# Joins on VectorE alone, up weights' low parts on GpSimd, conv taps read from PSUM

### What does this kernel compute?

```python
x = x + rmsnorm(y, norm_mix_post)            # y: the mixer's out projection
h = rmsnorm(x, norm_xa_pre)
q = (h @ w_q).reshape(b, s, 4, 256)          # k, v from the memory, made earlier
o = einsum('bhsm,bmhd->bshd', softmax(q k^T / 16), v)
x = x + rmsnorm(o @ w_o, norm_xa_post)
h = rmsnorm(x, norm_ffn_pre)
z = causal_dwconv(h @ w_up, conv_w, conv_b)  # 3 taps for each channel; 2 x 2816 channels
g, up = split(z, 2)
y = (gelu(g) * up) @ w_down
x = x + rmsnorm(y, norm_ffn_post)
```

### What was edited?

Seven edits, all behind the mixer:

1. DVE makes all eight tiles of a join. With it goes the low part of the third unit behind the join, after tile 3. POOL waits until all of `h_lo` is there before it adds the squares.
2. `first_three` takes the place of `first_two`: the third unit's tiles run two at a time from k = 4 on, and `average_again` stands directly behind. The query stage is reordered: weights' parts, `floor`, `factor_root` and `factor_invert` stand elsewhere between the queries, and `turn_factor` ahead of `score(0)`.
3. `inverse` and the eight restoring products are moved: for J1 behind the third head's read and the last softmax, for J2 to up unit 35 and behind POOL's last low part. `J2.evict` waits for the restored tiles one by one; in the down stage each output does too.
4. `table(f)` applies a function to one column, into a buffer that nothing reads, ahead of the first exponent, the J2 root, the first gelu and the last root.
5. In the up stage `even` works in place in PSUM, z is gone, the taps run one unit behind `even` and read PSUM; the last up tap, `gate` and `rest` use PSUM banks 4 and 7. PE waits for the taps, not `even`, of the unit six before. ACT casts the weights four units ahead behind `base`.
6. POOL makes all 40 low parts of up units 4 to 43.
7. DVE makes the first two down low parts at up units 42 and 43.

The diff, cut to its core:

```diff
+    def join(self, dve, k):
+        self.nc.vector.tensor_tensor(self.x[:, k], self.x[:, k], self.root_of, ALU.mult).then_inc(self.stretched, 1)
+        dve.wait_ge(self.stretched, k + 1)
+        self.nc.vector.tensor_tensor(self.y[:, k], self.x[:, k], self.y[:, k], ALU.add).then_inc(self.joined, 1)
...
+    def on_vector(self, dve, W, upto):
         dve.wait_ge(self.rooted, 1)
         dve.wait_ge(self.copied, KD)
...
+        for k in range(KD + 1):
+            if k < KD:
+                self.join(dve, k)
+            if k >= 1:
+                self.rest(dve, k - 1)
+            if k == 3:
+                W.lo(dve, upto)
+
+    def invert(self, dve):
         self.nc.vector.reciprocal(self.inverse, self.root_of).then_inc(self.inverted, 1)
 
...
     def on_pool(self, pool):
-        pool.wait_ge(self.rooted, 1)
-        pool.wait_ge(self.copied, KD)
...
-        self.nc.gpsimd.tensor_tensor(self.square_of, self.root_of, self.root_of, ALU.mult).then_inc(self.root_squared, 1)
+        pool.wait_ge(self.h_lo, KD)
         for k in range(0, KD, 2):
             pool.wait_ge(self.again, k + 2)
             self.nc.gpsimd.tensor_tensor(self.sq[:, k], self.sq[:, k], self.sq[:, k + 1], ALU.add).then_inc(self.paired, 1)
+        pool.wait_ge(self.rooted, 1)
+        self.nc.gpsimd.tensor_tensor(self.square_of, self.root_of, self.root_of, ALU.mult).then_inc(self.root_squared, 1)
+
+    def restore(self, pool):
         pool.wait_ge(self.inverted, 1)
-        pool.wait_ge(self.joined[0], len(self.mine[0]))
+        pool.wait_ge(self.joined, KD)
         for k in range(KD):
             self.nc.gpsimd.tensor_tensor(self.x[:, k], self.y[:, k], self.inverse, ALU.mult).then_inc(self.restored, 1)
...
+        def gate_bank(i):
+            return PS[:, (4, 7)[i % 2], 0:OWN]
...
+                def table(function):
+
+                    nc.scalar.activation(first[:, :], C["eps"][:, :], function)
...
                 J1.root(act)
+                W.hi(act, QUERY + 3)
                 J1.cast(act)
...
+                W.hi(act, QUERY + 4)
                 query(0)
                 query(1)
+                J1.factor_root(act)
                 query(2)
-                J1.factor_root(act)
+                W.hi(act, QUERY + 6)
+                table(ACT.Exp)
                 query(3)
+                W.hi(act, QUERY + 7)
+                exponent(0)
...
-                W.hi(act, BACK + 3)
+                table(ACT.Sqrt)
...
                 J2.root(act)
+                W.hi(act, UP + 3)
...
-                    nc.scalar.activation(ah[:, i], c[:, i % 2, 1], ACT.Copy).then_inc(a_hi, 1)
-
-                W.hi(act, UP + 4)
+                    nc.scalar.activation(ah[:, i], gate_bank(i), ACT.Copy).then_inc(a_hi, 1)
...
+                W.hi(act, UP + 5)
                 J2.factor_root(act)
...
+                W.hi(act, UP + 6)
+                table(ACT.Gelu_apprx_tanh)
+                for u in range(U):
+                    i, half = u // 2, u % 2
+                    if not half:
                         if i >= 2:
-                            act.wait_ge(gated if half == 0 else a_lo, i - 1)
-                        nc.scalar.activation(c[:, i % 2, half], z[:, i % 2, half, HALO:], ACT.Identity,
-                                             scale=column(C, "ffn_cw", HALO * 2 * FT + half * FT + i),
-                                             bias=column(C, "ffn_cb", half * FT + i)).then_inc(based, 1)
+                            cast(i - 2)
                         if i >= 1:
-                            (cast if half else gelu)(i - 1)
+                            gelu(i - 1)
+                    base(u)
+                    W.hi(act, UP + u + 5)
...
+                cast(FT - 2)
                 gelu(FT - 1)
+                table(ACT.Sqrt)
                 cast(FT - 1)
                 for n in range(KD):
                     W.hi(act, DOWN + 2 * n + 4)
                     act.wait_ge(W.used, DOWN + 2 * n + 2)
                     nc.scalar.activation(sq[:, n, own], down_bank(n), ACT.Square).then_inc(squared, 1)
                 act.wait_ge(averaged, 1)
+                act.wait_ge(J2.restored, KD)
...
                 for n in range(KD):
+                    W.lo(dve, OUT + n + 3)
                     J1.evict(dve, PS[:, n % 2, 0:T], n)
-                    W.lo(dve, OUT + n + 3)
                 dve.wait_ge(x_in, 16)
-                J1.on_vector(dve)
...
+                W.lo(dve, QUERY + 4)
+                J1.floor(dve, PS[:, 6])
                 query(0)
                 query(1)
+                J1.factor_invert(dve)
                 query(2)
-                J1.floor(dve, PS[:, 6])
...
                 read(1)
+                J1.invert(dve)
                 peaks(3)
+                W.lo(dve, BACK + 2)
...
                 for n in range(KD):
-                    if n == 0:
-                        dve.wait_ge(J1.restored, KD)
+                    dve.wait_ge(J1.restored, n + 1)
+                    W.lo(dve, BACK + n + 3)
                     J2.evict(dve, PS[:, n % 2, 0:T], n)
-                    W.lo(dve, min(BACK + n + 3, UP + 2))
...
+                J2.on_vector(dve, W, UP + 3)
...
                 def even(u):
+                    dve.wait_ge(W.used, UP + u + 1)
+                    nc.vector.tensor_tensor(up_bank(u), up_bank(u), J2.factor, ALU.mult).then_inc(zed, 1)
...
                     i, half = u // 2, u % 2
-                    dve.wait_ge(W.used, UP + u + 1)
-                    nc.vector.tensor_tensor(z[:, i % 2, half], up_bank(u), J2.factor, ALU.mult).then_inc(zed, 1)
...
+                        to = gate_bank(i) if half and j == HALO - 1 else c[:, i % 2, half]
+                        nc.vector.scalar_tensor_tensor(out=to, in0=up_bank(u)[:, j:j + OWN],
                                                        scalar=column(C, "ffn_cw", j * 2 * FT + half * FT + i),
                                                        in1=c[:, i % 2, half], op0=ALU.mult, op1=ALU.add).then_inc(done, 1)
...
-                    nc.vector.tensor_tensor(c[:, i % 2, 1], c[:, i % 2, 1], c[:, i % 2, 0], ALU.mult).then_inc(gated, 1)
+                    nc.vector.tensor_tensor(gate_bank(i), gate_bank(i), c[:, i % 2, 0], ALU.mult).then_inc(gated, 1)
...
-                    nc.vector.tensor_tensor(al[:, i], c[:, i % 2, 1], f32(ah[:, i]), ALU.subtract).then_inc(a_lo, 1)
...
+                    nc.vector.tensor_tensor(al[:, i], gate_bank(i), f32(ah[:, i]), ALU.subtract).then_inc(a_lo, 1)
+
+                W.lo(dve, UP + 4)
...
-                for i in range(FT):
-                    even(2 * i)
-                    taps(i, 0)
-                    if i >= 1:
+                for u in range(U):
+                    i, half = u // 2, u % 2
+                    even(u)
+                    if u >= 1:
+                        taps(u - 1)
+                    if half and i >= 1:
                         gate(i - 1)
-                    even(2 * i + 1)
-                    low(2 * i + 3)
-                    taps(i, 1)
-                    if i >= 1:
-                        rest(i - 1)
+                    if not half and i >= 2:
+                        rest(i - 2)
+                    if u == U - 9:
+                        J2.invert(dve)
+                    if u >= U - 2:
+                        W.one(dve, nc.vector, UP + u + 2)
+                taps(U - 1)
+                rest(FT - 2)
                 gate(FT - 1)
...
-                    for u in range(2 * n + (2 if n else 0), min(2 * n + 4, 2 * KD)):
+                    for u in range(2 * n + 2, min(2 * n + 4, 2 * KD)):
                         W.one(dve, nc.vector, DOWN + u)
+                    dve.wait_ge(J2.restored, n + 1)
...
-                pool.wait_ge(x_in, 16)
                 J1.on_pool(pool)
+                pool.wait_ge(scaled, TN * XH)
+                J1.restore(pool)
                 J2.on_pool(pool)
-                for u in range(ON_VECTOR, DOWN, 2):
+                for u in range(UP + 4, DOWN):
                     W.one(pool, nc.gpsimd, u)
+                J2.restore(pool)
...
+                def first_three(J, bank, freed, again):
...
+                        wh, wl = units[u]
+                        last = products(nc, bank(u), wh[:, k], wl[:, k], hi[:, k], lo[:, k], k == 0, k == KD - 1)
+                        if k == KD - 1:
+                            last.then_inc(W.used, 1)
+
                     for k in range(KD):
                         pe.wait_ge(J.h_lo, k + 1)
-                        for u, (wh, wl) in enumerate(units):
-                            last = products(nc, bank(u), wh[:, k], wl[:, k], hi[:, k], lo[:, k], k == 0, k == KD - 1)
-                            if k == KD - 1:
-                                last.then_inc(W.used, 1)
+                        tile(0, k)
+                        tile(1, k)
+                        if k == KD // 2:
+                            units.append(W.unit(pe, P))
```

(16 more changed lines are left out.)

97 lines of the change are left out of this document (36 added, 61 removed).

### What does the profiler show before the change?

The page is one execution under the profiler, slowest core; times in us unless marked ns, Lnnn a source line. Parts: engine busy times, 40 slices in busy tenths (PEclk is TensorE's granted clock), DMA queues, the critical chain, the costliest instruction groups (busy, mean ns, idle before and its releaser), DMA issues. The chain is left out here.

```text
span 937.4 us, 17983 instructions; the slowest of 8 cores (925.3 to 937.4 us)
## 1 busy us (share of the span) xinstructions
PE 813.8 (87%) x5676; PEld 760.3 (81%) x5676; DVE 629.5 (67%) x981; ACT 492.9 (53%) x904; POOL 278.2 (30%) x376
## 2 busy tenths in 40 slices
PE   2797879999999999999787889788966999997993
PEld 0796769798989897979677779677956999997993
DVE  3873347778787878787876385846477877875443
ACT  4673146575757575748468354534445555553330
POOL 0120035263636363636423000600063344330002
PEclk9987989999999999999789989779977888887997
DMA  6660020102010101011203364322322444454531
GB/s 185 212 181 29 12 69 1 46 1 69 1 46 2 46 2 46 2 46 69 64 6 136 89 205 144 104 68 69 113 89 81 169 163 175 159 183 147 163 93 45
DMA packets 32538, 82.74 MB, mean 88 GB/s; under 512 B 3504, under 2 KB 16560, under 8 KB 32448
## 3 DMA queue, kind: packets, MB, share of 16 engines
q1 hardware_dynamic: 32256, 81.07, 26.9%
q0 software_dynamic: 192, 0.53, 0.1%
HBM read 79.49 MB, written 2.11 MB: 87 GB/s over the span
## 5 line engine op out<-in xcount | busy, mean ns | idle before, releaser
L167 PE MATMUL PS<-blk_h_hi,all_res_whi 128*128 128x258 f32 x480 | 149.4, 311 | 25.6 <-DVE blk_h_lo L1357 13.0
L168 PE MATMUL PS<-blk_h_lo,all_res_whi 128*128 128x258 f32 x480 | 146.2, 305 | 0.0
L169 PE MATMUL PS<-blk_h_hi,all_res_wlo 128*128 128x258 f32 x480 | 145.9, 304 | 0.0
L140 ACT ACTIVATE all_res_whi<-all_res_raw 128x1024 fp32r<-128x1024 f32 (+1 forms) x100 | 109.9, 1101 | 35.6 <-PE PS L169 33.4
L167 PEld LDWEIGHTS PS<-blk_h_hi,all_res_whi 128*128 128x128 f32 x480 | 104.1, 217 | 28.3 <-issue 28.0
L1090 DVE TENSOR_TENSOR_SCAN sb_stick<-sb_leave,sb_start 128x514 f32<-128x514 f32 (+1 forms) x71 | 93.0, 1310 | 21.9 <-ACT sb_leave L997 17.1
L168 PEld LDWEIGHTS PS<-blk_h_lo,all_res_whi 128*128 128x128 f32 x480 | 104.6, 218 | 0.2
L169 PEld LDWEIGHTS PS<-blk_h_hi,all_res_wlo 128*128 128x128 f32 x480 | 104.2, 217 | 0.0
L902 POOL COPY sb_left<-sb_stick 128x2 f32<-128x2 f32 (+1 forms) x71 | 17.6, 248 | 210.7 <-DVE sb_stick L1090 210.7
L167 PE MATMUL PS<-all_h_h,all_res_kw_hi 128*128 128x256 f32 x256 | 75.7, 296 | 1.2 <-ACT sb_u L948 1.2
L154 POOL TENSOR_TENSOR all_res_wlo<-all_res_raw,all_res_whi 128x1024 fp32r<-128x1024 f32 x20 | 50.5, 2526 | 80.9 <-ACT all_res_whi L140 80.9
(11 more groups left out here) (335 smaller groups left out, 2564.3 us busy)
## 6 DMA issues: line engine op xcount, KB each, us to landing
all_res_raw<-w_up SPq DMA_DIRECT2D x44, 512.0 KB, 3.7
all_res_raw<-w_down SPq DMA_DIRECT2D x16, 704.0 KB, 4.5
all_res_raw<-w_kv SPq DMA_DIRECT2D x16, 512.0 KB, 3.7
all_x_x<-xT SPq DMA_DIRECT2D x7, 1024.0 KB, 5.4
all_res_raw<-w_out SPq DMA_DIRECT2D x8, 512.0 KB, 4.3
all_res_raw<-w_q SPq DMA_DIRECT2D x8, 512.0 KB, 4.0
all_res_raw<-w_o SPq DMA_DIRECT2D x8, 512.0 KB, 3.3
own_x<-xT SPq DMA_DIRECT2D x8, 192.0 KB, 7.0
```

The costliest lines, as they stand in the source:

```text
L140: self.nc.scalar.activation(hi, self.raw[u % self.RAW][:, 0:n], ACT.Copy).then_inc(self.hi_ready, 1)
L167: nc.tensor.matmul(out, wh, xh, start=start, stop=False)
L168: nc.tensor.matmul(out, wh, xl, start=False, stop=False)
L169: return nc.tensor.matmul(out, wl, xh, start=False, stop=stop)
```

### How long did it take before?

| what | value |
|---|---|
| time, median of 3 runs | 938.1 us (937.71 to 940.17) |
| the profiled execution's own time | 938.98 us |
| its span (core 1, the slowest) | 937.4 us |
| spans of the other cores | 925.3 to 936.9 us |
| PE busy on core 1 | 813.8 us, 87% |
| DVE, ACT, POOL busy | 629.5 (67%), 492.9 (53%), 278.2 (30%) us |
| granted clock, median of die 0 / die 1 | 0.906 / 0.941 |

### Faster or slower?

The kernel now needs 3.4% less time.

The changed kernel takes 906.5 us (median of 4 runs, 904.05 to 907.32) where the kernel before took 937.9: ratio 0.9658, 95% interval 0.9632 to 0.9684, 31.4 us faster. I had said 911, so the time lies in the range; several terms of the sum were off, in opposite directions. The profiled execution took 906.78 us.

The account below looks back on a forecast made before the run. PE was taken as the bound in the steady up stage on die 0, so gains only at seams: 9 + 1.3 + 11 + 0 + 5 + 1.3 = 27.6 us off core 1's 938.98, 911.4; forecast 911, range 900 to 925.

Parts of the forecast that it names:

- Join 1 to the back projection: From the first join through the softmax to the back projection: net 9 us saved, plus 1.3 for the table load.
- Second join to unit 8: From the J2 root to up unit 8's start: 45 us become 33, of which 11 saved was taken.
- The 7.82 us wait goes: PE's wait of 7.82 us ahead of up unit 4 goes, as POOL makes that low part behind the pairs.
- Steady up stage: The 36 up units behind the seam: 0 saved for the slowest core, PE being the bound on die 0.
- Up to down: Seam from up to down stage: wait of 6.0 us becomes 2.7 and slow matmuls behind it go; 5 us saved.
- Last load: ScalarE's table load ahead of the last root, paid earlier by a dummy: 1.3 us saved.
- down, 0: The down stage: nothing is removed there, so 0 saved.
- A: Rival: the chip takes gain back, clock 0.81 in later attention, back and down stages too: 920 us, chance 0.15.
- B: Rival: the softmax's wait with its slow clock and the seam to down stay, only moved in DVE's order: 923, chance 0.12.
- C: Rival: the up stage runs at clock 1.00 on both dies, 11.9 us more gained: 899.5, chance 0.07.
- D: Rival: DVE's SBUF reads stretch POOL's 40 low parts, which gate PE in every unit: slower, say 945, chance 0.05.
- E: Rival: taps reading PSUM still wait for POOL, 2.6 us each time, which eats the gain: 937, chance 0.03.

Follow-up runs that it names:

- e8: The change, but in both joins the third unit runs alone behind the first two: 925.3 us, no interval, on a chip where before took 963.7.
- e10: The change, but the first join's reciprocal and eight restoring products right behind that join again: J1 root to J2 root 84.5 to 87.3 us on cores 4 to 7.
- e5: The kernel before, with only the second join's eight restoring products moved behind POOL's last up low part: ratio to before 0.9972.
- e3: The change, but z is in SBUF again, POOL still making all 40 low parts: 931.8 us, 0.9909 of before.
- e2: The change, but from up unit 8 on VectorE makes odd units' low parts, a unit earlier than in the kernel before: 906.8 us.
- e7: The change, but VectorE makes odd units' low parts from unit 9 on, as late as in the kernel before: ratio 0.9744 (0.9426 to 1.0061).
- e12: The change, but VectorE's taps stand right behind `even` of the same unit: 919.4 us, 0.9662 of before on that chip.
- e9: The change, but taps right behind `even` of the same unit and VectorE's late odd low parts, z in PSUM: units 8 to 43 take 109.2 to 112.5 us.
- e4: The change without its four dummy activations (the `table` calls): 909.6 us, 0.9666 of before.

### Why the prediction came out as it did

*Join 1 to the back projection, 9 and 1.3 for the table:* measured 9 on core 1, 7 to 12 elsewhere. The waits went where the forecast said (3.96 to 0.53; 2.16 new ahead of the third head), but e8 and e10 give the third unit and the moved reciprocal little or no part in it. What is left are the reordered queries and the load; no run took the queries' order alone, so that stays open.

*Second join to unit 8, 11: mis-sized, measured 8.1 on core 1 (45.0 to 36.9), 6.7 to 8.0 on cores 4 to 7.* "The 7.82 us wait goes" was right and its reason wrong. I read PE's releaser (POOL's low part) and took the restoring ahead of it for the cause; POOL's own row would have named ScalarE's cast (e5), and a cast behind `base` is the same wait again ahead of unit 6. I had 1.9 for it and 33 for unit 8; 3.36 came, and 24 matmuls in 5.3 us in place of 2.9 behind it, which together are the 3.9 that unit 8 came late. The chain of waits of after, core 1:

```profile
692.40 1.05 ACT all_res_whi L140
693.59 2.38 POOL all_res_wlo L154
...
696.21 0.55 PE PS L167
```

The longer wait starts earlier: the first `even` came at 21.6 to 23.0 behind the root where I had 20.0. The join itself was sized well: on core 5 the last remainder ends 11.9 behind the root (11.8). Behind it stands one cost that I had not seen: the halo product of the factor, two columns wide, took 1.80 on core 5 beside a low part on POOL (0.16 in e5 with POOL idle). VectorE, then POOL:

```profile
696.30 1.80 DVE L1803 TENSOR_TENSOR blk_R<-blk_R,halo_in 128x2 f32<-128x2 f32 x1
```

```profile
695.69 2.39 POOL L154 TENSOR_TENSOR all_res_wlo<-all_res_raw,all_res_whi 128x1024 fp32r<-128x1024 f32 x1 [0.20 <-POOL all_res_wlo L154]
```

*Steady up stage, 0 for the slowest core: the step that failed.* Measured 10.3 at full clock (113.9 to 103.6), 7 to 9 on cores 4 to 7 and 12.2 on core 1. I took core 1's 0.81 as the kernel's and "PE is the bound" with it. At that clock a pair takes PE 6.40 us, just over VectorE's 6.26, so PE hid the other bound. Core 6's 9.73 of 10 showed it, and I put down its waits as nothing for the slowest core: my own 3.16 less 2.87 for a unit is 10.4 over 36 units. I gave 3.16 as if from rows 5, but 82 matmuls in 10 us make 2.93 a unit; what supports 3.16 is the whole stage, 113.9/36. What carries the gain: z in PSUM lets POOL make all 40 low parts (with z in SBUF, e3, the stage takes 126.3 to 129.0), and then either the taps one unit behind (e2, e7) or the low parts off VectorE (e12) is enough, 103.6 to 104.0 each; without either (e9) 6 to 9 of the 10.3 are gone. No run kept z in SBUF with the taps behind and the low parts split, so whether that much needs PSUM is not shown.

*Up to down, 5:* 3 to 6 (3.6 on core 1). The waits are 3.9 in place of 2.7; the slow clock behind them is gone on four cores only (1.00 in that stretch, 0.84 to 0.94 on the others, 0.75 to 0.80 before).

*Last load, 1.3, and down, 0:* the load's 1.3 came (e4; from the last square's start to the root's end 3.05 on core 6 of before, 1.82 after). But the down stage lost as much: from the first to the second output's square it took 9.09 after in place of 7.92, with the wait of 0.94 in between, so the last stretch stayed at 61 us. "Nothing is removed, 0" had no room for a new wait.

On core 5, the slowest of the profile after, the parts are 9.6, 6.7, 7.0, 5.6 and less than 0.1, 28.8 in all, against 10.3 (with the first load), 11, 0, 5 and 1.3, 27.6 in all. That too much at the second join and at the last load nearly made up for the missing up stage is luck; the total is better than its terms. Two signs that I had named failed as well: a wait of 3.36 stands ahead of unit 6 where I allowed none over 3, and unit 8 came 36.9 behind the J2 root, not 33. Of the rivals, A did not come: the down stage ran at 1.00. B did not either (3.96 to 0.53, 5.99 to 2.07). C came in part: the up stage ran at 1.00 on die 0 and at 0.94 to 0.98 on die 1. D and E did not: POOL's low parts took 2.4 and two taps 1.06.

### What carries over to other kernels?

Follow a wait one row further than its releaser: who was that engine waiting for? On an engine that runs in written order, add up one period with its waits before calling another engine the bound, and do it on a core at full clock. Two waits that stand in a row hide each other, so that taking one away shows nothing until the next is gone.

### What did the runs show of the hardware?

The 0.81 clock did not follow from density alone. From 730 to 810 us of after, PE was busy for 80.00 of 80 us on seven cores and 78.14 on core 1, whose stage ended within; die 0's four stood at 1.00 throughout, cores 4 and 5 at a mean of 0.97. In the profiled execution of before die 0 had 0.81 from 740 to 810 us, with PE busy for 70.00 of 70. The Trainium skill (TensorE: Matmul & The Clock Gate, Part 1) says that 13/16 holds while three cores of a die run dense matmuls; that 0.81 occurs agrees, that this load always brings it does not.

In these runs a VectorE operation with two inputs in SBUF that began beside a POOL subtraction ended with it, a small one too: 128x2 took 1.80 us, against 0.16 in e5 with POOL idle; with an input in PSUM, taps beside POOL's 67.68 us in 80 kept their 0.5 each.
